# Denominators on 64 partitions: ones beside each head's values, and a key ring of four chunks

## The chip, the cores and the metric

The kernel runs on the eight cores of one Trainium2 chip, the same program on each core with one batch element per core: one prompt of 4,096 rows and one sample of 64 rows with a cache of 2,048. The cores don't talk to each other. The metric is the device time of the slowest core in microseconds; lower is better. A profile shows one execution on its slowest core. The engines are named as the profile names them: PE (TensorE), DVE (VectorE), ACT (ScalarE), POOL (GpSimd) and SP (SyncE, which here issues every DMA).

## The reference, cut to what matters

One trunk layer: a normalised and modulated input goes through one combined projection into a gMLP part and an attention part, both results go through one output projection, and a SwiGLU feed-forward follows. The part that the change touches is the attention of eight heads:

```python
def attend(q, k, v, q_pos, k_pos):
    s = jnp.einsum('bqhd,bkhd->bhqk', q, k).astype(jnp.float32) * SCALE
    mask = (k_pos[None, :] // CHUNK) <= (q_pos[:, None] // CHUNK)
    s = jnp.where(mask[None, None], s, jnp.finfo(jnp.float32).min)
    p = jax.nn.softmax(s, axis=-1).astype(v.dtype)
    return jnp.einsum('bhqk,bkhd->bqhd', p, v)

# x: 4096 x 1024 and 64 x 1024 per core; 8 heads, q and k of 96, v of 64
y_b = attention(q, k, v)
x = x + g1 * (jnp.concatenate([y_a, y_b], axis=-1) @ w['w_out'])
x = x + g2 * ((jax.nn.silu(gate) * up) @ w['w_ffn_out'])
```

The kernel computes exp(s) without a maximum, multiplies it with the values, and divides by the sum of the exp at the end. The sum is the denominator of this text.

## The kernel before, in words

The work goes in nine blocks: block 0 is the sample (64 rows), blocks 1 to 8 are the prompt in pieces of 512 rows. A block has three stages. First the gMLP projections (L1298, L1308). Then latents, queries, keys and values of its four tiles of 128 rows. Then attention, in units: a unit is two tiles of 128 keys against the 512 queries of one head. Block n has 2n units per head, so 16n in all. Into the second and third stage PE has the feed-forward of the block before woven in by a table of counts (L1250 is its first matrix with the gate, L1263 its second). Blocks 0 and 1 have no feed-forward to weave in; they carry the preparation of the weights instead (w_ada at L1176, w_ffn_out). Block 2 also converts w_ffn_in to bf16 piece by piece as it is loaded, through a ring of three (L1514 on ACT, L1516 on DVE). A last stage 9 holds the feed-forward of the sample and of block 8. Each block ends with the output projection: eight banks, each with four matmuls on the gMLP result (L1491), three on the first six heads (L1495), and then for all banks the last one on heads 6 and 7 (L1500). The first tile of weights of the next block's gMLP values (s_win_v) is loaded into the place of this block's output weights, so its load waits for L1500.

Attention keeps two tiles per chunk of 1,024 keys: KR (keys) and VT (values), a ring of NKR slots filled from s_k and s_v in device memory. The keys and values of the block itself lie in KO and at V_OWN. A head's values in VT take 65 columns per 128 keys: 64 values and a column of ones. PE multiplies them with the exp (L1457), so PSUM bank 4 gets 64 rows of results and, on partition 64, the denominators. At a head's end ACT copies the 65 partitions to OSB in RS (L1735). DVE takes the reciprocal of the one row in two halves (L2001). SP then issues a DMA that reads that row and writes it to 64 partitions (`R_R`, 128 KB for 512 queries), waiting first for `v_rec`. DVE multiplies OSB by it into VY (`stack`, L1987) some units later (`late`), waiting for the DMA. The semaphore `v_yb` counts the products; the output projection waits for six heads at L1495 and for eight at L1500. In block 1 two of four OSB buffers lie in KR, so the chunk loads of block 2 wait for all of block 1's products (`v_yb` 16).

Each engine has one stream of instructions in program order, with waits on semaphores. SP's stream is the order of the slots: for each slot first the broadcast of a head that ended, then the chunk loads (`KLOAD`, placed at the slot whose values matmul frees the ring's place), then the input loads, feed-forward weights, pieces and stores.

```python
    def osb(n, h):
        ...
            return KRf, h % 2 * TB, (2 + h % 2) * TB
        late = 2 * B.U + 1 if n < 2 else min(B.U + 1, 4)
```

Of the kernel before, what the change touches and what calls it, by code (L numbers as in the profile page):

```python
# [6 lines left out]
F32 = mybir.dt.float32  # L7
# [9 lines left out]
TB = 512  # L17
# [7 lines left out]
NKR = 6  # L25
# [221 lines left out]
V_OWN, V_RING = 0, 2080  # L247
# [98 lines left out]
ldc_bc0 ldc_bc1 g_ccb p_cT v_cT p_ckv a_cv v_cred_X g_crs v_ckn g_ckr p_ckT a_ckT st_c0 st_c1  # L346
# [10 lines left out]
mr0 mr1 mr2 kr0 kr1 kr2 kr3 kr4 kr5 bc0 bc1  # L357
# [3 lines left out]
def build_program():  # L361
# [50 lines left out]
    s_v = [dram(f"s_v{v}", [8 * 128, 2080], "Internal", BF16) for v in range(2)]  # L412
# [11 lines left out]
    VT = sb("VT", 2080 + NKR * 520, BF16)  # L424
# [9 lines left out]
    RS = sb("RS", 4096, F32)  # L434
# [6 lines left out]
    RSb = T(RS.h.bitcast(BF16), 8192)  # L441
# [8 lines left out]
    KRf = T(KR.h.bitcast(F32), NKR * 512)  # L450
# [65 lines left out]
    def unit(B, u):  # L516
# [37 lines left out]
    def heads(n):  # L554

        return 4 if n < 2 else 2

    def osb(n, h):

        if n == 0:  # L560
            return RS, R_OSB + h % 4 * 64, R_R + h % 4 * 64
        if n == 1 and h % 4 >= 2:
            return KRf, h % 2 * TB, (2 + h % 2) * TB
        return RS, R_OSB + h % 2 * TB, R_R + h % 2 * TB

    def bc(n, h):

        if n < 2:
            if h % 4 < 2:
                return S["bc%d" % (h % 4)], 16 * (2 * n + h // 4 + 1)  # L570
            return S["ldc_bc%d" % (h % 2)], 64 + 16 * (2 * n + h // 4 + 1)
        return S["bc%d" % (h % 2)], 16 * (4 + 4 * (n - 2) + h // 2 + 1)
# [68 lines left out]
    def sp_program(e):  # L641
# [1456 lines left out]
```

## Time and profile before

| | us |
|---|---|
| median of 3 runs | 2432.11 (2427.88 to 2540.74) |
| the profiled execution | 2428.66 |
| its span on the slowest core, core 1 | 2427.1 |
| spans of the eight cores | 2397.3 to 2427.1 |
| PE busy | 2101.5 (87% of the span) |
| DVE busy | 999.2 (41%) |
| ACT busy | 1058.3 (44%) |
| POOL busy | 526.2 (22%) |

The profiled execution lies 3.5 us under the median. The table is a mean over stages that differ: PE is busy for two thirds to three quarters of the time in blocks 0 to 2 and for over nine tenths from block 3 on. So a gain is to be looked for where PE waits, stage by stage: block 0's attention runs from about 165 to 254 us, block 1 from 254 to 431, block 2 to 714, block 3 to 940, block 4 to 1174, block 5 to 1421, block 6 to 1682, block 7 to 1958, block 8 to 2249, and the last stage to the end. The chain of waits, followed back from the last instruction, lies on PE for 65% of the span and on DMA for 12%.

### The profile page before, as it was taken

How to read it: one execution, taken by the hardware profiler on the slowest of the kernel's cores; microseconds unless marked ns; L12 is line 12 of the kernel's file. 1: busy time of each engine (PE TensorE's matmuls, PEld its weight loads, DVE VectorE, ACT ScalarE, POOL GpSimd, SP SyncE). 2: the span in 40 equal slices, each digit the busy share in tenths (PEclk: the TensorE clock that was granted, in tenths of full speed). 3: DMA queues.
4: the chain of work that ended last, by engine and by line, in shares of the span. 5: the costliest groups of instructions: out<-in, count | busy, mean ns of one | idle time of the engine just before them, and what ended most of it. 6: DMA issues, size and time to landing. Idle time of an engine off the chain costs nothing.

```text
span 2427.1 us, 35294 instructions; the slowest of 8 cores (2397.3 to 2427.1 us)
## 1 busy us (share of the span) xinstructions
PE 2101.5 (87%) x10769; PEld 984.0 (41%) x10769; DVE 999.2 (41%) x1493; ACT 1058.3 (44%) x1584; POOL 526.2 (22%) x846
## 2 busy tenths in 40 slices
PE   5665666766889999899989998999999998999698
PEld 1222322332335444444444444444444454444443
DVE  2424346353446444544454345433633344322332
ACT  1322232333424543465346544765367635766110
POOL 3421150150115011501250125011600124000001
PEclk9776768888999999999999999999999999999799
DMA  6999687699884766576657666667456563555854
GB/s 190 228 273 271 219 275 140 190 283 235 188 227 140 177 142 186 180 151 140 198 178 154 127 198 177 142 143 196 151 155 142 135 194 119 113 128 133 256 188 128
DMA packets 292759, 436.36 MB, mean 180 GB/s; under 512 B 67701, under 2 KB 217370, under 8 KB 288225
## 3 DMA queue, kind: packets, MB, share of 16 engines
q1 hardware_dynamic: 292578, 434.11, 67.3%
q8 instruction: 94, 1.54, 0.3%
q14 instruction: 87, 0.71, 0.1%
HBM read 356.32 MB, written 60.73 MB: 172 GB/s over the span
## 4 chain that ended last, share of the span: by engine, by line
PE 65%; DMA 12%; issue 7%; SPq 5%; DVE 4%; ACT 3%; POOL 3%; DVEq 0%; ACTq 0%; POOLq 0%
PE ps L1250 20%; PE ps L1263 10%; PE ps L1457 9%; PE ps L1446 8%; SPq L648 5%; DMA FR<-w_ffn_in 3%; DMA XE<-x_p 2%; PE ps L1308 2%; DMA RS<-RS 2%; PE ps L1176 2%; PE ps L1345 2%; DMA MR<-s_win_v 1%; PE ps L1491 1%; PE ps L1298 1%; PE ps L1352 1%
## 5 line engine op out<-in xcount | busy, mean ns | idle before, releaser
L1720 ACT ACTIVATE RS<-ps 128x1024 bf16<-128x1024 f32 (+2 forms) x600 | 570.8, 956 | 406.2 <-PE ps L1446 393.7
L1250 PE MATMUL ps<-H,FR 128*128 128x512 bf16 x2816 | 692.8, 385 | 27.0 <-DVE TG L1881 26.1
L1250 PEld LDWEIGHTS ps<-H,FR 128*128 128x128 bf16 x2816 | 272.2, 99 | 340.4 <-issue 54.9
L1457 PE MATMUL ps<-RS,VT 128*65 128x512 bf16 (+4 forms) x1288 | 336.9, 350 | 28.3 <-ACT RS L1735 24.1
L1263 PE MATMUL ps<-FR,AT 128*128 128x512 bf16 x1408 | 349.3, 378 | 3.4 <-DMA FR<-s_ffn_out 3.2
L1446 PE MATMUL ps<-QT,KR 96*128 96x512 bf16 (+1 forms) x1024 | 277.6, 362 | 32.1 <-ACT RS L1720 24.6
L2001 DVE RECIPROCAL RS<-RS 1x256 f32<-1x256 f32 (+1 forms) x136 | 207.1, 1554 | 210.5 <-ACT RS L1735 209.7
L1012 POOL TENSOR_SCALAR SM<-SM 128x1 f32<-128x1 f32 (+3 forms) x132 | 33.9, 256 | 948.6 <-ACT XN L1557 687.9
L1071 POOL TENSOR_TENSOR XB<-TH,XB 128x512 f32<-128x512 f32 (+1 forms) x66 | 83.6, 1266 | 610.1 <-DVE TH L1894 610.1
L1263 PEld LDWEIGHTS ps<-FR,AT 128*128 128x128 bf16 x1408 | 135.3, 97 | 163.5 <-issue 10.1
L1014 POOL TENSOR_TENSOR SM<-SM,CF 128x1 f32<-128x1 f32 (+3 forms) x132 | 189.8, 1438 | 19.6
L1457 PEld LDWEIGHTS ps<-RS,VT 128*65 128x65 bf16 (+1 forms) x1288 | 128.7, 114 | 156.3 <-issue 55.1
L1881 DVE SCALAR_TENSOR_TENSOR TG<-TH,ps 128x512 f32<-128x512 f32 (+1 forms) x198 | 124.8, 630 | 153.7 <-ACT TH L1608 151.9
L1608 ACT ACTIVATE TH<-ps 128x512 f32<-128x512 f32 (+1 forms) x198 | 109.4, 554 | 175.8 <-PE ps L1250 168.4
L1885 DVE TENSOR_TENSOR AT<-ps,TG 128x512 bf16<-128x512 f32 x176 | 121.8, 692 | 118.8 <-PE ps L1250 107.5
L1987 DVE TENSOR_TENSOR VY<-RS 64x512 bf16<-64x512 f32 (+1 forms) x68 | 42.8, 629 | 283.5 <-DMA RS<-RS 283.2
L1446 PEld LDWEIGHTS ps<-QT,KR 96*128 96x128 bf16 x1024 | 93.5, 101 | 147.8 <-issue 48.3
L1176 PE MATMUL ps<-SF,CF 128*2 128x512 f32 x192 | 103.6, 690 | 12.9 <-DMA SF<-w_ada 12.9
L1894 DVE TENSOR_TENSOR TH<-ps,H 128x512 f32<-128x512 f32 x64 | 44.2, 691 | 95.8 <-PE ps L1263 89.8
L1630 ACT ACTIVATE XN<-XB 128x1024 bf16<-128x1024 f32 x32 | 33.8, 1055 | 108.1 <-DVE XB L2025 107.9
L1704 ACT ACTIVATE KO<-ps 96x1024 bf16<-96x1024 bf16 (+1 forms) x33 | 33.2, 1006 | 103.8 <-PE ps L1422 103.8
L1308 PE MATMUL ps<-MR,HT 128*128 128x512 bf16 (+1 forms) x264 | 62.1, 395 | 16.9 <-DMA MR<-s_win_v 16.9
(182 smaller groups left out, 2109.7 us busy)
## 6 DMA issues: line engine op xcount, KB each, us to landing
FR<-s_ffn_in SPq DMA_DIRECT2D x176, 512.0 KB, 5.3
FR<-s_ffn_out SPq DMA_DIRECT2D x396, 128.0 KB, 3.8
SF<-w_ada SPq DMA_DIRECT2D x24, 1024.0 KB, 9.7
FR<-w_ffn_in SPq DMA_DIRECT2D x44, 512.0 KB, 7.0
KR<-s_k SPq DMA_DIRECT2D x112, 192.0 KB, 4.7
XE<-x_p SPq DMA_DIRECT2D x32, 512.0 KB, 6.9
XB<-x_p SPq DMA_DIRECT2D x32, 512.0 KB, 5.6
MR<-s_wout SPq DMA_DIRECT2D x16, 1024.0 KB, 6.7
```

What stands on the lines that cost most here:

```text
L648: e.dma_start(out=out, in_=in_).then_inc(sem, 16)
L1014: e.tensor_tensor(out=out, in0=x, in1=half, op=ALU.pow).then_inc(sem, 1)
L1176: ins = e.matmul(PS[5 + half](0, 2, 0, (1, 512)), lhsT=CF(0, 128, C_SC + (2 * x + c) * 2, (1, 2)), rhs=sf(l, c * 1024 + half * 512, (1, 51 ...
L1250: ins = e.matmul(PS[F.bank(b)](0, 128, 0, (1, fb.NQ)), lhsT=FR(0, 128, u * 512 + kc * 256 + part * 128, (1, 128)), rhs=h2_of(fb, kc), star ...
L1263: ins = e.matmul(PS[F.bank(b)](0, fb.rows, 0, (1, 512)), lhsT=at_of(fb, j, tt * fb.rows, fb.rows), rhs=FR(0, 128, u * 512, (1, 512)), star ...
L1308: ins = e.matmul(PS[(4 + tt) % 5](0, rows, 0, (1, 512)), lhsT=HT(0, 128, kc * TB + tt * rows, (1, rows)), rhs=MR(0, 128, w + kc * 512, (1, ...
L1446: ins = e.matmul(PS[k](0, rk, col % 512 + c0, (1, NQ - c0)), lhsT=buf(0, kp, ko, (1, rk)), rhs=QT(0, kp, h * TB + c0, (1, NQ - c0)), start ...
L1457: ins = e.matmul(PS[4](0, 65, c0, (1, NQ - c0)), lhsT=VT(0, rk, vo, (1, 65)), rhs=RSb(0, rk, pb + col + c0, (1, NQ - c0)), start=(w == 0 a ...
L1720: e.activation(out=RSb(0, rk, pb + off, *dims), in_=PS[2 * (u % 2)](0, rk, off, *dims), func=AF.Exp, scale=SCALE).then_inc(S["a_exp"], 1)
L1881: e.scalar_tensor_tensor(out=TG(0, 128, 0, (1, fb.NQ)), in0=TH(0, 128, (i % 2) * TB, (1, fb.NQ)), scalar=1.0, in1=PS[F.bank(b)](0, 128, 0, ...
L1885: e.tensor_tensor(out=at_of(fb, i, 0, fb.NQ), in0=PS[F.bank(b + 1)](0, 128, 0, (1, fb.NQ)), in1=TG(0, 128, 0, (1, fb.NQ)), op=ALU.mult).th ...
L2001: e.reciprocal(out=den, in_=den).then_inc(S["v_rec"], 1)
```

## The change

Every head's values get 64 columns of ones in place of one, so a tile of VT is 128 columns wide: 64 values, 64 ones. The values matmul then has 128 columns of weights and writes 128 partitions: results on 0 to 63 and the denominator 64 times on 64 to 127. ACT copies 128 partitions to OSB, DVE takes the reciprocal of 64 partitions, reading from 64 to 127 and writing to 0 to 63, and multiplies at once. The broadcasts and their semaphores are gone, and so are the buffers in KR and the wait for `v_yb` ahead of chunk loads. OSB has two buffers in all blocks, and the reciprocals have one. To make room, the ring has four chunks (6 before), and RS is shorter. s_v is 4,096 columns wide (2,080 before), so value loads and stores move about twice the bytes, in as many packets.

```diff
-NKR = 6
+NKR = 4
-V_OWN, V_RING = 0, 2080
+V_OWN, V_RING = 0, 4096
-    s_v = [dram(f"s_v{v}", [8 * 128, 2080], "Internal", BF16) for v in range(2)]
+    s_v = [dram(f"s_v{v}", [8 * 128, 4096], "Internal", BF16) for v in range(2)]
-    VT = sb("VT", 2080 + NKR * 520, BF16)
+    VT = sb("VT", 4096 + NKR * 1024, BF16)
-    RS = sb("RS", 4096, F32)
+    RS = sb("RS", 3584, F32)
@@ kv_load
                 q.wait_ge(S["st_own"], 32 * (B.n - 1))
-                q.wait_ge(S["v_yb"], 16)
-            ld(VT(0, 128, V_RING + sl * 520, (1, w // 128 * 65)), s_v[B.v].d(h * 128 * 2080 + c_ * 520, (2080, 128), (1, w // 128 * 65)), KR_S[sl])
+            ld(VT(0, 128, V_RING + sl * 1024, (1, w)), s_v[B.v].d(h * 128 * 4096 + c_ * 1024, (4096, 128), (1, w)), KR_S[sl])
@@ the stream of SP, at the slots of attention
-                if B and F.p3(0) <= s:
-                    k = s - F.p3(0)
-                    for x in ((k,) if k < B.K else (B.K, B.K + 1)):
-                        h = head_end(B, x - (1 if n < 2 else 2))
-                        if h is not None:
-                            buf, o, r = osb(n, h)
-                            q.wait_ge(S["v_rec"], 2 * (8 * n + h + 1))
-                            q.wait_ge(S["v_yb"], 8 * n + h - heads(n) + 1)
-                            ld(buf(0, 64, r, (1, B.NQ)), buf(64, 1, o, (0, 64), (1, B.NQ)), bc(n, h)[0])
@@ POOL, once
-        e.memset(VT(0, 128, 64, (65, 80), (1, 1)), 1.0)
+        e.memset(VT(0, 128, 64, (128, 64), (1, 64)), 1.0)
@@ PE, values
-                    ins = e.matmul(PS[4](0, 65, c0, (1, NQ - c0)), lhsT=VT(0, rk, vo, (1, 65)),
+                    ins = e.matmul(PS[4](0, 128, c0, (1, NQ - c0)), lhsT=VT(0, rk, vo, (1, 128)),
@@ ACT, a head's end
-                    q.wait_ge(S["v_yb"], 8 * n + h - heads(n) + 1)
+                    q.wait_ge(S["v_yb"], 8 * n + h - 1)
-                    e.activation(out=osb(n, h)[0](0, 65, osb(n, h)[1], (1, NQ)), in_=PS[4](0, 65, 0, (1, NQ)), func=AF.Copy).then_inc(S["a_osb"], 1)
+                    e.activation(out=RS(0, 128, osb(h), (1, NQ)), in_=PS[4](0, 128, 0, (1, NQ)), func=AF.Copy).then_inc(S["a_osb"], 1)
@@ DVE, normalise(k)
-                        den = osb(n, h)[0](64, 1, osb(n, h)[1] + part * w, (1, w))
                         q.wait_ge(S["a_osb"], 8 * n + h + 1)
-                        e.reciprocal(out=den, in_=den).then_inc(S["v_rec"], 1)
-                h = head_end(B, k - late)
-                if h is not None:
-                    stack(h)
+                        q.wait_ge(S["v_yb"], 8 * n + h)
+                        e.reciprocal(out=RS(0, 64, R_R + part * w, (1, w)), in_=RS(64, 64, osb(h) + part * w, (1, w))).then_inc(S["v_rec"], 1)
+                        if part:
+                            q.wait_ge(S["v_rec"], 2 * (8 * n + h + 1))
+                            e.tensor_tensor(out=VY(64 * (h % 2), 64, (h // 2) * TB, (1, NQ)), in0=RS(0, 64, osb(h), (1, NQ)),
+                                            in1=RS(0, 64, R_R, (1, NQ)), op=ALU.mult).then_inc(S["v_yb"], 1)
...
-            for k in range(B.K, B.K + late + 1):
-                normalise(k)
+            normalise(B.K)
```

Two places show how instructions move. The first is DVE at the end of block 2: the last three heads' reciprocals and products, up to the additions behind the output projection (L2025 before, L1989 now). TH is the scaled feed-forward result, HT the next block's input. Before:

```order
374 L1829 TENSOR_SCALAR HT<-HT,CF 128x512 x8
375 L1894 TENSOR_TENSOR TH<-ps,H 128x512
376 L2001 RECIPROCAL RS<-RS 1x256
377 L1987 TENSOR_TENSOR VY<-RS 64x512
378 L2001 RECIPROCAL RS<-RS 1x256
379 L1894 TENSOR_TENSOR TH<-ps,H 128x512 x2
380 L2001 RECIPROCAL RS<-RS 1x256
381 L1987 TENSOR_TENSOR VY<-RS 64x512
382 L2001 RECIPROCAL RS<-RS 1x256
383 L1987 TENSOR_TENSOR VY<-RS 64x512
384 L2025 TENSOR_TENSOR XB<-ps,XB 128x512 x8
```

Now:

```order
377 L1802 TENSOR_SCALAR HT<-HT,CF 128x512 x8
378 L1867 TENSOR_TENSOR TH<-ps,H 128x512
379 L1965 RECIPROCAL RS<-RS 64x256 x2
380 L1968 TENSOR_TENSOR VY<-RS 64x512
381 L1867 TENSOR_TENSOR TH<-ps,H 128x512 x2
382 L1965 RECIPROCAL RS<-RS 64x256 x2
383 L1968 TENSOR_TENSOR VY<-RS 64x512
384 L1989 TENSOR_TENSOR XB<-ps,XB 128x512 x8
```

Before, the product at 381 is that of head 6 and stands between the two halves of head 7's reciprocal; now each head's product follows its own reciprocals, and no product waits for a DMA.

The second is SP at the end of block 1, from the last slots' stores to the first load of the next block's weights. Before:

```order
194 L648 DMA KR<-KR 64x1x512
195 L648 DMA s_ffn_out<-SO 128x2x512 x2
196 L648 DMA KR<-KR 64x1x512
197 L648 DMA KR<-s_k 96x512
198 L648 DMA VT<-s_v 128x260
...
209 L648 DMA FR<-w_ffn_in 128x8x128 x5
210 L648 DMA s_ffn_in<-FR 128x2048
211 L648 DMA FR<-w_ffn_in 128x8x128
212 L648 DMA MR<-s_win_v 128x4096
```

Now:

```order
179 L631 DMA s_ffn_out<-SO 128x2x512 x2
180 L631 DMA KR<-s_k 96x512
181 L631 DMA VT<-s_v 128x512
...
188 L631 DMA FR<-w_ffn_in 128x8x128 x5
189 L631 DMA s_ffn_in<-FR 128x2048
190 L631 DMA FR<-w_ffn_in 128x8x128
191 L631 DMA MR<-s_win_v 128x4096
```

The two broadcasts (KR<-KR) are gone, and so is the wait for all products ahead of the chunk loads; of those there are four pairs in place of six, which the rows left out repeat.

## Rows read from the trace of the kernel before

**Rows 1.** Stretches: length, busy us by engine, then granted clock, DMA share, GB/s.
```profile
254.00:431.00 177.00, 118.02 (x495) 47.34 (x496) 81.53 (x108) 44.88 (x86) 45.61 (x72) 0.79 0.79 211
431.00:714.00 283.00, 213.24 (x1027) 98.74 (x1025) 128.19 (x182) 101.62 (x160) 57.85 (x92) 0.87 0.85 225
714.00:940.00 226.00, 210.68 (x1089) 101.31 (x1088) 109.74 (x156) 96.95 (x152) 57.00 (x92) 0.98 0.65 167
...
1958.00:2249.00 291.00, 277.65 (x1412) 132.95 (x1411) 103.27 (x144) 176.18 (x234) 55.18 (x86) 0.99 0.50 131
```

**Rows 2.** Waits of the whole span: who for whom, us in total, times, longest.
```profile
DVE VY L1987 <- DMA RS<-RS: 283.2, 53, 11.7
```

**Rows 3.** PE in order of time, ends of blocks 2, 3, 4: start, us, ..., idle before.
```profile
710.75 3.44 PE L1500 MATMUL ps<-MR,VY 128*128 128x512 bf16 x8 [5.98 <-DVE VY L1987]
...
936.92 3.57 PE L1500 MATMUL ps<-MR,VY 128*128 128x512 bf16 x8 [5.44 <-DVE VY L1987]
...
1172.76 1.89 PE L1500 MATMUL ps<-MR,VY 128*128 128x512 bf16 x8 [2.94 <-DVE VY L1987]
```

**Rows 4.** DVE in order of time, end of block 2: head 7's second half and product.
```profile
701.17 1.74 DVE L2001 RECIPROCAL RS<-RS 1x256 f32<-1x256 f32 x1
709.92 0.69 DVE L1987 TENSOR_TENSOR VY<-RS 64x512 bf16<-64x512 f32 x1 [7.00 <-DMA RS<-RS]
```

**Rows 5.** PE in order of time, end of block 1 and start of block 2.
```profile
416.48 1.44 PE L1495 MATMUL ps<-MR,VY 128*128 128x512 bf16 x3 [3.57 <-DVE VY L1987]
...
452.45 9.76 PE L1308 MATMUL ps<-MR,HT 128*128 128x512 bf16 x32 [14.04 <-DMA MR<-s_win_v]
```

**Rows 6.** SP's DMA issues in order of time, the same place.
```profile
412.31 0.90 SPq L648 DMA_DIRECT2D s_ffn_out<-SO  x2
...
428.57 11.62 SPq L648 DMA_DIRECT2D FR<-w_ffn_in  x5
...
442.91 1.40 SPq L648 DMA_DIRECT2D MR<-s_win_v  x1
```

**Rows 7.** DVE in order of time, the same place.
```profile
430.09 4.88 DVE L2025 TENSOR_TENSOR XB<-ps,XB 128x512 f32<-128x512 f32 x8 [7.37 <-PE ps L1500]
437.13 0.69 DVE L1516 CAST FR<-FR 128x1024 bf16<-128x1024 f32 x1 [2.16 <-DMA FR<-w_ffn_in]
```

**Rows 8.** PE in order of time, in block 1's attention.
```profile
396.89 0.93 PE L1457 MATMUL ps<-RS,VT 128*65 128x512 bf16 x2 [4.82 <-ACT RS L1735]
```

**Rows 9.** PE's waits from 590 to 640 us (block 2).
```profile
PE ps L1250 <- DVE TG L1881: 11.5, 4, 4.5
```

**Rows 10.** PE's waits from 714 to 940 us (block 3).
```profile
PE ps L1250 <- DVE TG L1881: 2.8, 3, 1.8
```

**Rows 11.** Groups by form, 714 to 2233 us: line, ..., count, busy us, mean ns, idle.
```profile
L1250 PE MATMUL ps<-H,FR 128*128 128x512 bf16 x2112 | 524.1, 382 | 5.3 <-DVE TG L1881 5.3
L1457 PE MATMUL ps<-RS,VT 128*65 128x512 bf16 x909 | 276.8, 381 | 11.2 <-ACT RS L1735 9.9 <-ACT RS L1720 0.6
```

**Rows 12.** Groups of DVE by form, whole span, same columns.
```profile
L2001 DVE RECIPROCAL RS<-RS 1x256 f32<-1x256 f32 x120 | 202.6, 1720 | 203.0 <-ACT RS L1735 202.4
L1885 DVE TENSOR_TENSOR AT<-ps,TG 128x512 bf16<-128x512 f32 x176 | 121.8, 692 | 118.8 <-PE ps L1250 107.5
L1987 DVE TENSOR_TENSOR VY<-RS 64x512 bf16<-64x512 f32 x60 | 41.0, 684 | 281.6 <-DMA RS<-RS 281.4
```

**Rows 13.** DMA issues: out<-in, count, KB each, median us to landing.
```profile
VT<-s_v SPq DMA_DIRECT2D x112, 130.0 KB, 5.0
...
RS<-RS SPq DMA_DIRECT2D x60, 128.0 KB, 6.5
s_k<-KO SPq DMA_DIRECT2D x9, 768.0 KB, 7.1
...
s_v<-VT SPq DMA_DIRECT2D x11, 520.0 KB, 9.4
```

**Rows 14.** A stretch with one broadcast in flight, the columns of rows 1.
```profile
2242.00:2244.00 2.00, 2.00 (x11) 0.88 (x9) 0.00 (x0) 0.00 (x0) 0.00 (x0) 1.00 0.87 27
```

More of the change, by code:

```diff
@@ L524, in unit @@
                 for s in range(8):
-                    out.append((KR, sl * 1024 + s * 128, V_RING + sl * 520 + s * 65, 128, 96, 0, s * 64))
+                    out.append((KR, sl * 1024 + s * 128, V_RING + sl * 1024 + s * 128, 128, 96, 0, s * 64))
             else:
-                out.append((KO, h * TB, V_OWN + h * 260, 64, 96, 0, 0))
+                out.append((KO, h * TB, V_OWN + h * 512, 64, 96, 0, 0))
         elif w < B.U - 2:
@@ L531, in unit @@
                 kl = 2 * (w % 4) + s
-                out.append((KR, sl * 1024 + kl * 128, V_RING + sl * 520 + kl * 65, 128, 96, 0, s * 512))
+                out.append((KR, sl * 1024 + kl * 128, V_RING + sl * 1024 + kl * 128, 128, 96, 0, s * 512))
         else:
@@ L535, in unit @@
                 r = 2 * (w - (B.U - 2)) + s
-                out.append((KO, h * TB + r * 128, V_OWN + h * 260 + r * 65, 128, 100, r * 128, s * 512))
+                out.append((KO, h * TB + r * 128, V_OWN + h * 512 + r * 128, 128, 100, r * 128, s * 512))
         return h, w, out
@@ L551, in tab_count, with osb @@
         return sum(1 for b in BL[:B.n] for x in range(b.NT) if x % 2 == t % 2) + t // 2 + 1
[L554 to L572, printed above, removed]
+    def osb(h):
+        return R_OSB + h % 2 * TB
     def sf(l, off, *dims):
@@ L876, in sp_program @@
                 q.wait_ge(S["a_cv"], 8 * g + 8)
-                ld(s_v[1].d(g * 260, (2080, 128), (128 * 2080, 8), (1, 260)), VT(0, 128, V_RING if g % 2 else V_OWN, (260, 8), (1, 260)), S["st_c%d" % (g % 2)])
+                ld(s_v[1].d(g * 512, (4096, 128), (128 * 4096, 8), (1, 512)), VT(0, 128, V_RING if g % 2 else V_OWN, (512, 8), (1, 512)), S["st_c%d" % (g % 2)])
             if i >= 6 and i % 4 == 2:
@@ L1575, in act_program @@
                 q.wait_ge(S["g_mask"], 3)
-                e.activation(out=VT(0, 128, (V_RING if j // 4 % 2 else V_OWN) + (j % 4) * 65, (260, 8), (1, 64)), in_=PS[2 + j % 2](0, 128, 0, (64, 8), (1, 64)),
+                e.activation(out=VT(0, 128, (V_RING if j // 4 % 2 else V_OWN) + (j % 4) * 128, (512, 8), (1, 64)), in_=PS[2 + j % 2](0, 128, 0, (64, 8), (1, 64)),
                              func=AF.Copy).then_inc(S["a_cv"], 1)
@@ L1699, in act_program @@
                     q.wait_ge(S["g_rsA"], idx + 1)
-                    e.activation(out=VT(0, rows, V_OWN + t * 65, (260, 8), (1, 64)), in_=PS[1](0, rows, 0, (64, 8), (1, 64)), func=AF.Copy,
+                    e.activation(out=VT(0, rows, V_OWN + t * 128, (512, 8), (1, 64)), in_=PS[1](0, rows, 0, (64, 8), (1, 64)), func=AF.Copy,
                                  scale=SM(0, rows, S_ST + ST_A + 7 * t + 5, (1, 1))).then_inc(S["a_V"], 1)
@@ L1981, in dve_program @@
                     bg(BGAT[(n, 1 + s)])
-            def stack(h):
-                q.wait_ge(*bc(n, h))
-                buf, o, r = osb(n, h)
-                e.tensor_tensor(out=VY(64 * (h % 2), 64, (h // 2) * TB, (1, NQ)), in0=buf(0, 64, o, (1, NQ)),
-                                in1=buf(0, 64, r, (1, NQ)), op=ALU.mult).then_inc(S["v_yb"], 1)
-            late = 2 * B.U + 1 if n < 2 else min(B.U + 1, 4)
             def normalise(k):
```

15 lines of the change are left out of this document (7 added, 8 removed).

## The prediction

> **What bounds the kernel now.** I read first the stretches of the blocks [rows 1]. The reader is to see two kernels in them. From 714 us on PE is busy for 93% of block 3 (210.68 of 226) and 95% of block 8 (277.65 of 291), at a granted clock of 0.98 to 0.99, with the DMA engines at 0.50 to 0.65. In blocks 1 and 2 PE is busy for 67% and 75% at 0.79 and 0.87 of the clock, and the DMA share is 0.79 and 0.85. So a wait taken away is worth something at the few places where PE stands still, and these are early. Then the waits of the whole span: DVE stood 283.2 us for the broadcasts [rows 2], which is the largest number that the change can touch. But DVE is busy for 41% of the span, and its idle time is worth nothing by itself. What counts is who waited behind it. For that I read PE in order of time: L1500 waited 5.98, 5.44 and 2.94 us for the last head's product at the ends of blocks 2, 3 and 4 [rows 3], L1495 3.57 us at the end of block 1 [rows 5], and behind blocks 5 to 8 there is no such wait. Under 15% of DVE's 283 us can reach PE.
>
> **The change, part by part.**
>
> *The values matmul with 128 columns.* 1,288 matmuls get full weights. With 65 columns one takes 381 ns, and the feed-forward's, with 128 columns and the same 512 moving, 382 [rows 11]. I take 0. Columns that are not moved cost nothing; both rows are from the same dense stretch.
>
> What 63 more active columns do to the clock has no row of its own. The nearest is that the feed-forward's 128-column matmuls, 2,112 of them, ran in blocks whose clock was 0.98 to 0.99 [rows 1, 11] with all eight cores at work, so I take no drop and keep a drop as a rival. The Trainium skill (TensorE: Matmul & The Clock Gate, Part 1) speaks against the change here: it says that with several cores of a die in dense matmuls a peak-current limiter lowers the clock, and that this depends on the data. By the rule the sum would be the last rival's; by the rows it is unchanged.
>
> *ACT and DVE.* ACT's copy has the same 512 elements per partition on 128 partitions in place of 65. DVE's reciprocals are the same in number and elements (1,720 ns for 256) on 64 partitions in place of one. No row has a reciprocal on more than one partition. Products on 64 partitions take 684 ns and on 128 692 [rows 12], so partitions cost nothing in a product, and I take 0 for both. If a reciprocal did cost more with partitions, the ends of blocks would show it first. The product itself only moves forward, from some units after the head's end to right behind its second reciprocal. That puts 0.7 us ahead of the next gate product there, where it used to stand behind a wait of 5 us, and it is covered by that time. POOL's memset of ones grows from 80 to 4,096 columns, before the first cache rows have landed: 0.
>
> *The ends of blocks 2, 3 and 4.* After block 2 head 7's second reciprocal began at 701.17, because the product of head 6 ahead of it waited for its broadcast; then came 1.74 us, the broadcast, and the product at 709.92 [rows 4]. Without broadcasts head 7's product is ready about 698, and PE, which came to L1500 at 710.75 - 5.98 = 704.8, finds it ready with 7 us in hand. So the waits go whole: 5.98 + 5.44 + 2.94 = 14.4 us. PE also fell to its lower clock in the first two: the eight matmuls took 3.44 and 3.57 us against 1.89 after block 4 [rows 3], that is 3.2 us more. Nothing else is late there: the next thing is the additions of L2025, which follow PE.
>
> *The end of block 1.* The 3.57 us before L1495 go [rows 5]: head 5's product no longer stands behind others. More is behind it. SP stood until 422 us for the last product before it could issue chunk loads and then w_ffn_in at 428.57 [rows 6]. Now it goes on at 412.3 + 0.9 with four pairs of chunk loads (8 issues of some 0.4 to 0.5 us) and reaches w_ffn_in before 418, so the pieces land before DVE has made its additions. These end at 430.09 + 4.88 = 435.0, or 431.4 with PE 3.57 earlier; the first cast was at 437.13, waiting for its piece [rows 7], and then runs at once. The load of s_win_v stands behind the second cast: 442.91 before, about 434 now, some 9 us earlier. PE waited 14.04 us for it [rows 5]. All of the 9 us (the 3.57 are in them) reach PE, as it still waits there. I take 9.0; the bounds are 3.6 (the load lands no sooner) and 17.6 (3.57 + 14.04).
>
> *Inside blocks 1 and 2.* A broadcast reads one partition: with one in flight and little else, the DMA engines were 0.87 busy and moved 27 GB/s [rows 14], and it took 6.5 us to land [rows 13]. Sixteen of them lie in blocks 1 and 2, ahead of loads on which ACT and PE wait. In block 1 PE waited 4.82 us for ACT, which waited for an input load [rows 8]; I take 4, between 0 and 6. In block 2 four gate products held PE for 11.5 us from 590 to 640 [rows 9], behind pieces of w_ffn_in; I take 3, between -3 and 11.5, since most of it is the loads themselves. In block 3 PE waited 2.8 us for gate products [rows 10], of which about 2.4 stand behind DVE's wait for a broadcast; I take 2.4.
>
> *Twice the bytes of values.* Up to 714 us this adds 6 stores of 0.52 MB, 16 chunk loads of 0.13 MB and 8 of 0.06 MB, 5.7 MB. At 225 GB/s [rows 1] that is 25 us of DMA time, if bytes set it and all of it is on the path. If packets set it, it is nothing, since their number stays. The store s_v<-VT (1,024 packets of 520 B) took 9.4 us, s_k<-KO (768 of 1,024 B) 7.1 [rows 13]: 9.2 ns per packet in both. I take it near the packet end, 1.5 us against the change, bounds 0 and 25. The Trainium skill (DMA: Bandwidth & Descriptors, Why small descriptors are slow) charges a descriptor its 32-byte beats and three more: 35 against 20 cycles, so by the page the store would grow to about 16 us (an estimate from it and the row); that would put the sum near the rival on bytes.
>
> *Four chunks in place of six.* A chunk's load may start when the values matmuls of the chunk four before it are done, and its first scores come ten units later. A unit holds four attention matmuls, 0.22 us each at least by L1500 [rows 3], so ten units are 9 us or more, woven-in work aside, and the loads land in 5.0 [rows 13]. I take 0 in blocks 3 to 8. In block 0 the units are shorter, and up to 2 us may be lost; that is in the bounds of the bytes.
>
> **The sum.** -14.4 - 3.2 - 9.0 - 4 - 3 - 2.4 + 1.5 = -34.5. The profiled execution took 2428.7, so 2394 us. It stood 3.5 us under the median of the runs shown; against that median the forecast is 1.6% less.
>
> **The rivals.** (a) *The freed DMA engines pay more.* If the broadcasts really held the queues of blocks 1 and 2, the upper bounds come in: 8.6 us more at the end of block 1, 2 in block 1, 8.5 in block 2, and some 5 us of input loads in block 0: 24 us more, 2370. For it speaks the share of 0.87 at 27 GB/s; against it that block 2 moved 225 GB/s on the whole, broadcasts and all. (b) *The bytes count.* The opening is DMA-bound, 25 us come back less what I took: 2394 + 23 = 2417. For it speaks the share of 0.85 in block 2; against it the two stores. (c) *Another wait takes the place.* PE reaches L1500 and the load of s_win_v, which can't start before it, is what comes next: the end of block 1 gives only its 3.6 and the interiors of blocks 1 and 2 nothing, 12.4 less: 2407. (d) *The wider matmuls cost clock: slower.* Blocks 3 to 8 are 1,535 us, 95% of it PE at 0.98 to 0.99. One point of clock there costs 1,535 x 0.95 x 0.01 / 0.99 = 14.7 us; the gain of 34.5 is gone at 2.4 points, and from 5.7 points it is slower by over 2%. At 0.93 it is 2394 + 88 = 2482. Against it speaks that the clock did not differ for the wide matmuls of the feed-forward, which are over twice as many. That the change doesn't do what it says is no rival: no broadcast is left in SP's stream.
>
> **How the numbers follow.** Forecast 0.53, (a) 0.18, (b) 0.11, (c) 0.14, (d) 0.04. The forecast's own range is 2382 to 2406, by the bounds of the small terms. With (b) and (c) and most of (a) the range is 2368 to 2420, which leaves out (d) and tails on both sides, 2 in 10. Two per cent, about what a measurement of this kernel can tell from no change, is 49 us: a time under 2383 is faster, over 2481 slower. Faster: (a) almost whole and a little of the forecast, 0.22. Slower: (d), 0.03. Within: 0.75.
>
> **What would show it.** Right: no wait before L1500 and L1495 at the ends of blocks 1 to 4, and eight matmuls in 1.9 us there; s_win_v issued 9 us earlier after block 1, and PE's wait for it near 9; DVE's waits for DMA almost gone while the length of block 8 stays at 291 us; reciprocals at 1.7 us; the wide values matmul at 0.38 us; the clock of blocks 3 to 8 at 0.98 or more. Wrong: a store of s_v well over 9.4 us, block 0 or the stretch before it longer by 5 us or more, a wait of PE for a chunk (KR), a reciprocal over 2 us, or a lower clock in the dense blocks.

## The result, and the profile after

The changed kernel takes 0.9874 of the time of the kernel before, with an interval of 0.983 to 0.992: 1.3% less. The profiled execution took 2394.77 us against 2428.66, 33.9 us less, where I had forecast 2394 and 34.5 less. The median over all four executions is 2441.35 us (2486.43 for the kernel before beside it), outside my range, because in two of the four of each kernel the cores of one die had a lower clock, for which the range made no allowance; ratios and times below are taken without such executions.

The stretches between the first last-head matmuls (L1473) of the blocks' ends, slowest core, core 3. The columns are those of [rows 1]; the three rows are blocks 1, 3 and 8:

```profile
252.00:424.00 172.00, 113.59 (x491) 45.94 (x490) 81.00 (x106) 45.05 (x86) 45.62 (x72) 0.81 0.73 229
...
693.00:914.00 221.00, 208.99 (x1093) 99.78 (x1091) 109.96 (x156) 97.12 (x152) 57.01 (x92) 0.98 0.59 177
...
1922.00:2215.00 293.00, 279.23 (x1418) 129.97 (x1417) 104.28 (x145) 176.38 (x234) 54.73 (x86) 0.99 0.45 138
```

Against [rows 1] the DMA share fell in each (0.79 to 0.73, 0.65 to 0.59, 0.50 to 0.45) while GB/s rose: the engines move more bytes in less time. Block 8 is no shorter and its clock is the same. PE in order of time on the same core, at the end of block 1 (the first matmuls on six heads, L1468, were L1495 before), at the start of block 2, and at the ends of blocks 2 and 4:

```profile
411.87 1.49 PE L1468 MATMUL ps<-MR,VY 128*128 128x512 bf16 x3
...
442.36 9.85 PE L1281 MATMUL ps<-MR,HT 128*128 128x512 bf16 x32 [9.47 <-DMA MR<-s_win_v]
...
693.11 1.89 PE L1473 MATMUL ps<-MR,VY 128*128 128x512 bf16 x8
...
1142.38 1.89 PE L1473 MATMUL ps<-MR,VY 128*128 128x512 bf16 x8
```

No wait stands before L1468 or L1473 any more, and after block 2 the eight matmuls take 1.89 us in place of 3.44 [rows 3]; after block 3 they take 1.89 on every core, in place of 3.57. The wait for s_win_v is 9.47 us in place of 14.04 [rows 5]. SP issued that load here:

```profile
432.93 1.79 SPq L631 DMA_DIRECT2D MR<-s_win_v  x1
```

That is 10.0 us earlier than before [rows 6], by the slowest core of each; on the mean of the eight cores it is 6.4 us (428.5 against 435.0). What the change added costs PE and DVE nothing. By form, DVE over the whole span, then PE and its weight loads from 700 to 2200 us:

```profile
L1965 DVE RECIPROCAL RS<-RS 64x256 f32<-64x256 f32 x128 | 216.0, 1722 | 220.1 <-ACT RS L1708 219.6
```

```profile
L1430 PE MATMUL ps<-RS,VT 128*128 128x512 bf16 x907 | 276.0, 381 | 11.5 <-ACT RS L1708 10.1 <-ACT RS L1693 0.6
...
L1430 PEld LDWEIGHTS ps<-RS,VT 128*128 128x128 bf16 x1048 | 97.2, 97 | 134.4 <-issue 32.9
```

A reciprocal on 64 partitions takes 1,722 ns and on one 1,720, a product 684 ns as before [rows 12]; a values matmul takes 381 ns either way [rows 11]. One new wait has come. PE's waits in block 0 (160 to 260 us):

```profile
PE ps L1419 <- DMA VT<-s_v: 26.3, 6, 10.2
```

The table sets the lengths side by side, each the median of the eight cores, from one L1500 (L1473) to the next; block 0 is from its first scores. The forecast's terms are sorted into the same stretches; a wait at a block's end falls to that block, and the eight matmuls behind it to the next.

| block | before | changed | difference | forecast |
|---|---|---|---|---|
| 0 | 84.3 | 88.2 | +3.9 | 0 to +1.5 |
| 1 | 178.9 | 169.4 | -9.5 | -7.6 |
| 2 | 277.3 | 263.7 | -13.6 | -14.4 |
| 3 | 224.1 | 215.4 | -8.7 | -9.4 |
| 4 | 235.8 | 229.2 | -6.6 | -4.6 |
| 5 | 246.4 | 244.8 | -1.6 | 0 |
| 6 to 8 | 828.1 | 828.7 | +0.6 | 0 |

### The profile page after: what moved, and what is told of

Its sections match the earlier page's. It is cut to its first block, busy times and chain, and to the rows that moved or that the text cites. A ratio compares the mean times of both kernels' runs of the same rounds, so it can differ in the third digit from the quotient of the medians.

```text
span 2393.1 us, 35158 instructions; the slowest of 8 cores (2368.3 to 2393.1 us)
## 1 busy us (share of the span) xinstructions
PE 2088.3 (87%) x10769; PEld 965.5 (40%) x10769; DVE 1000.9 (42%) x1493; ACT 1059.4 (44%) x1584; POOL 529.9 (22%) x846
## 4 chain that ended last, share of the span: by engine, by line
PE 72%; DMA 7%; issue 6%; SPq 4%; ACT 4%; DVE 3%; POOL 3%; DVEq 0%; ACTq 0%; POOLq 0%
PE ps L1223 21%; PE ps L1236 12%; PE ps L1430 9%; PE ps L1419 9%; SPq L631 3%; PE ps L1149 3%; PE ps L1281 3%; PE ps L1464 2%; DMA FR<-w_ffn_in 2%; PE ps L1271 2%; PE ps L1468 2%; PE ps L1318 2%; PE ps L1325 1%; ACT RS L1693 1%; DMA SF<-w_ada 1%
## 5 line engine op out<-in xcount | busy, mean ns | idle before, releaser
L1430 PE MATMUL ps<-RS,VT 128*128 128x512 bf16 (+4 forms) x1288 | 335.2, 348 | 25.8 <-ACT RS L1708 24.2
L1965 DVE RECIPROCAL RS<-RS 64x256 f32<-64x256 f32 (+1 forms) x144 | 220.5, 1566 | 237.1 <-ACT RS L1708 236.5
L1419 PE MATMUL ps<-QT,KR 96*128 96x512 bf16 (+1 forms) x1024 | 277.3, 362 | 47.8 <-DMA VT<-s_v 26.3
L1430 PEld LDWEIGHTS ps<-RS,VT 128*128 128x128 bf16 (+1 forms) x1288 | 113.2, 99 | 160.6 <-issue 53.5
L1281 PE MATMUL ps<-MR,HT 128*128 128x512 bf16 (+1 forms) x264 | 64.6, 407 | 13.6 <-DMA MR<-s_win_v 13.6
L1464 PE MATMUL ps<-MR,UY 128*128 128x512 bf16 (+1 forms) x264 | 69.8, 388 | 4.5 <-DVE CF L1747 4.4
```

What stands on the lines that cost most here:

```text
L1281: ins = e.matmul(PS[(4 + tt) % 5](0, rows, 0, (1, 512)), lhsT=HT(0, 128, kc * TB + tt * rows, (1, rows)), rhs=MR(0, 128, w + kc * 512, (1, ...
L1419: ins = e.matmul(PS[k](0, rk, col % 512 + c0, (1, NQ - c0)), lhsT=buf(0, kp, ko, (1, rk)), rhs=QT(0, kp, h * TB + c0, (1, NQ - c0)), start ...
L1430: ins = e.matmul(PS[4](0, 128, c0, (1, NQ - c0)), lhsT=VT(0, rk, vo, (1, 128)), rhs=RSb(0, rk, pb + col + c0, (1, NQ - c0)), start=(w == 0 ...
L1464: e.matmul(PS[i](0, rows, 0, (1, 512)), lhsT=UY(0, 128, g * TB + tt * rows, (1, rows)), rhs=MR(0, 128, oa + g * 1024 + half * 512, (1, 512 ...
L1965: e.reciprocal(out=RS(0, 64, R_R + part * w, (1, w)), in_=RS(64, 64, osb(h) + part * w, (1, w))).then_inc(S["v_rec"], 1)
```

## The experiments

They ask what the broadcasts cost besides DVE's waiting for them, what held SP at the end of block 1, what block 0 lost by, and whether 128 weight columns are free; two versions of the change are built from the answers. Block lengths are medians of the eight cores as in the table. The chips differ a little: on the second one, block 2 took about 270 us in every kernel that keeps the change. The kernel before was timed on each.

### What the broadcasts cost besides being waited for

```diff
+                if B and F.p3(0) <= s:
+                    k = s - F.p3(0)
+                    for x in ((k,) if k < B.K else (B.K, B.K + 1)):
+                        h = head_end(B, x - (1 if n < 2 else 2))
+                        if h is not None:
+                            q.wait_ge(S["v_rec"], 2 * (8 * n + h + 1))
+                            if n:
+                                q.wait_ge(S["dum"], 16 * (8 * n + h))
+                            w = 496 if n else 60
+                            ld(RS(0, 64, 3584 + (0 if n else 60 * h), (1, w)), IDX(0, 1, 0, (0, 64), (1, w)), S["dum"])
```

> The changed kernel with a DMA at each head's end, at the place in the stream of DMA issues and behind the same wait for the reciprocals as the broadcasts of the kernel before, that reads one partition of constants and writes it to 64 partitions of spare memory (496 columns of 4 B, 60 in block 0). Nobody waits for it but the next one of its kind. It tells what the broadcasts cost by their traffic and by SP's waiting, apart from DVE's waiting for them. Theory, by the terms of my forecast: the waits at the ends of blocks 2 to 4 (14.4 and 3.2 us) and block 3's 2.4 stay gone; the interiors of blocks 1 and 2 lose again what I put down to traffic (4 and 3 us) and some of the end of block 1: 5 to 12 us slower than the changed kernel, ratio to before 0.990 to 0.993. Rival (the broadcasts' traffic is nothing, all the gain was the waits): within 2 us of the changed kernel. Other rival (most of the gain was traffic): 20 us slower or more.

Measured: ratio to before 0.9963 (0.9941 to 0.9984). Blocks 0 to 5 took 88.6, 179.0, 268.6, 223.2, 233.3 and 250.7 us. So 9 us of the gain are left and 22 to 25 are gone, though DVE waits for no DMA: the size of the other rival (20 us or more), not the 5 to 12 us that I expected. What is left lies in block 2. Blocks 3 to 5 took 707.2 us together, against 706.3 before and 689.4 in the changed kernel, so there all of the gain is gone. No wait stands before the last-head matmuls; it has moved. The end of block 4, core 2, first SP's issues, then PE, then the stretch:

```profile
1157.65 0.47 SPq L632 DMA_DIRECT2D RS<-CB  x1
1158.28 0.47 SPq L632 DMA_DIRECT2D KR<-s_k  x1
...
1167.75 0.61 SPq L632 DMA_DIRECT2D MR<-s_win_v  x1
```

```profile
1165.23 1.89 PE L1484 MATMUL ps<-MR,VY 128*128 128x512 bf16 x8
...
1178.22 2.29 PE L1292 MATMUL ps<-MR,HT 128*128 128x512 bf16 x5 [4.19 <-DMA MR<-s_win_v]
```

```profile
1165.00:1178.00 13.00, 9.03 (x42) 3.92 (x40) 7.90 (x12) 7.60 (x13) 4.95 (x12) 0.96 1.01 302
```

SP stands for the head's reciprocals until 1157.65; only then come the four pairs of chunk loads for the next block, up to 1167, and s_win_v's load behind them meets DMA engines at a share of 1.01. In the changed kernel (slowest core, core 3) the chunk loads went out from 1131.78 to 1136.25, 6 us ahead of the last-head matmuls, s_win_v's at 1144.35, and PE found it there:

```profile
1151.02 7.07 PE L1281 MATMUL ps<-MR,HT 128*128 128x512 bf16 x32
```

The median landing of s_win_v's load was 5.2 us in the changed kernel and 7.2 in this one, on the slowest core of each. Over the eight cores PE waited for it 5.5, 2.5 and 4.9 us on the mean at the starts of blocks 3, 4 and 5, against 0.7, 0.1 and 0.0 in the changed kernel and 0.3, 0.1 and 1.0 before. Two more runs split this, and one more the count. In the first, shown against the run above, the DMA is left out and only SP's wait stays:

```diff
-                            if n:
-                                q.wait_ge(S["dum"], 16 * (8 * n + h))
-                            w = 496 if n else 60
-                            ld(RS(0, 64, 3584 + (0 if n else 60 * h), (1, w)), IDX(0, 1, 0, (0, 64), (1, w)), S["dum"])
```

> The run with broadcasts that nobody waits for was 1.2% slower than the changed kernel (ratio to before 0.996 against 0.987): block 1 took 179 us in place of 169, block 2 269 in place of 264, blocks 3, 4 and 5 took 223, 233 and 251 in place of 215, 229 and 245, with new waits of PE for s_win_v's load at their starts. This run keeps SP's waits for the reciprocals at each head's end and leaves the DMAs out. Theory (the transfer itself costs, in the DMA queues): block lengths as in the changed kernel, 169, 264, 215, 229, 245, ratio 0.987. Rival (what SP's standing delays behind it costs): block lengths as in the run with the DMAs, ratio 0.996.

Measured, of one execution: blocks 1 to 5 at 174.7, 271.1, 219.7, 229.5 and 243.7 us. The run with 65 weight columns (below), nearest to the changed kernel on this chip, had 170.8, 269.2, 216.5, 229.0 and 244.9. So SP's waits alone cost about 4 us in block 1, 2 in block 2 and 3 in block 3, and nothing after that, by one execution of each. Of the 4 us, 3 are one wait: SP stood for the last head of block 0 with s_win_u's load behind it, and PE waited 4.0 us for that on the mean (0.8 with 65 columns). Neither theory holds alone. No ratio stands for this run.

In the second the DMA is there for the last head only:

```diff
-                        if h is not None:
+                        if h == 7 and n:
```

> As the run with broadcasts that nobody waits for, but only for the last head of blocks 1 to 8 (8 in place of 72). Theory (the last head's broadcast lies in the queues in front of the load of s_win_v, issued some us behind it; the others in blocks 3 to 5 lie beside work and cost nothing): blocks 3, 4 and 5 stay at 223, 233 and 251 us, PE's wait for s_win_v at their starts at 5.5, 2.5 and 4.9 us, block 2 at 269 or little less; block 1 goes back to 170 to 172 us, since its loss came from the seven broadcasts inside it; ratio to before 0.992 to 0.993. Rival (the interior ones cost): blocks 3 to 5 at 215, 229, 245 and ratio 0.987 to 0.989.

Measured: ratio 0.9853 (0.9825 to 0.9881); blocks 1 to 5 at 169.2, 270.5, 218.2, 230.0 and 246.9 us. Beside the same neighbour that is about 2 us more in each of blocks 3 and 5, 1 in 2 and 4, and 1.6 less in block 1. My theory that the last head's transfer does it falls: it is 4 us in all, within the interval. And the others:

```diff
-                        if h is not None:
+                        if h is not None and h < 7:
```

> As the run with broadcasts that nobody waits for, without the last head's: 64 of 72 are left. With all 72, block 1 was 9.6 us longer than in the changed kernel, block 2 4.9, blocks 3, 4, 5 7.8, 4.1 and 5.9; with only the last heads' the blocks 3 to 5 were at 218, 230 and 247. Theory (a backlog at the block's end: broadcasts of the last two heads, the next block's chunk loads, then s_win_v): without the last one blocks 3 to 5 get back at least half, 219, 231 and 247, and block 1, whose loss lies inside it, stays at 176 us or more. Rival (the transfers inside the blocks do all of it): the lengths stay as with all 72.

> The changed kernel itself, unaltered, as the measure for the runs beside it on this chip: on another chip the kernel before took 0.5% longer and block 2 of all changed kernels 270 us in place of 264. Expected: blocks 0 to 5 (median over the cores) at 88, 170, 264 to 270, 216, 229, 245 us; ratio to before 0.984 to 0.991.

Measured: the changed kernel again 0.9862 (0.9809 to 0.9915), blocks 0 to 5 at 88.3, 169.1, 265.5, 215.4, 230.2, 245.0; with the first seven heads' transfers 0.9927 (0.9891 to 0.9964), blocks 1 to 5 at 172.5, 267.3, 219.9, 232.0, 247.4. The medians are 2401.3 and 2418.9 us, so these transfers with SP's waits for them cost 16 us (by the ratios) to 18 (63 transfers, as block 0's last is left out too). About half of the loss in blocks 3 to 5 came back without the last one, as expected; block 1 did not stay at 176. The parts, 16 to 18 and 4, make 20 to 22 of 22 to 25. How much of the first is packets and how much SP's waiting in the same places isn't separated.

### What held SP at the end of block 1

```diff
                 q.wait_ge(S["st_own"], 32 * (B.n - 1))
+                q.wait_ge(S["v_yb"], 16)
```

> The changed kernel with the wait of the chunk loads for all eight products of block 1 put back (v_yb 16). My forecast put the earlier load of s_win_v after block 1 down to SP not standing at that wait. In the trace the last product is at 414.9 on the core where SP comes to the wait at 412.9, so that the wait is 3 us now and 10 us before. Theory (what held SP was that the products were late behind their broadcasts, not the wait itself): nothing changes, PE's wait for s_win_v at the start of block 2 stays at 9.7 us on the mean of the cores, block 2 at 264 us, ratio 0.987. Rival (the wait as such): s_win_v 3 us or more later, block 2 at 267 us or more.

Measured: ratio 0.9856 (0.9803 to 0.9909) and PE's wait for s_win_v 9.7 us on the mean, as in the changed kernel. The profile is of a longer execution (2447.67 us, granted clock 0.91 to 0.93), so its block lengths aren't used. That agrees with the theory, but little was at stake. On the mean of the eight cores s_win_v went out 9.8 us behind the first last-head matmul in the kernel before, 8.9 in the changed one and 9.0 here. The load stands behind the second cast of a piece, and DVE comes to the casts behind its additions, which wait for these matmuls. So neither the late products nor the wait held this load by more than 0.9 us against PE; the run that takes it out from behind the casts (s_win_v early, further below) ends PE's wait.

### What block 0 lost by

```diff
+N0 = 6
-        return i % NKR, KR_S[i % NKR], 32 * (i // NKR + 1)
+        return sl, KR_S[sl], 32 * sum(1 for j in range(i + 1) if slot_of(j) == sl)
+    def slot_of(i):
+        return i % N0 if i < 16 else (i - 16) % NKR
+    def kvb(sl):
+        return (KR, sl * 1024, VT, V_RING + sl * 1024) if sl < NKR else (H2, (sl - NKR) * 2048, H2, (sl - NKR) * 2048 + 1024)
```

> The changed kernel with six chunk slots in block 0 alone: two more slots lie in H2, which nothing uses there; from block 1 on the ring has four as before, and every byte moved is the same. In the changed kernel block 0's attention (first scores to the last output projection matmul) took 82.7 to 91.6 us on the eight cores, median 88, against 84 before the change, and PE waited 26 to 28 us for value chunks. Theory (the ring of four is what block 0 lost by): the waits for chunks fall to 15 us or less and the stretch to 84 us; the whole is 4 us shorter, ratio to the kernel before 0.986. Rival (the DMA engines are full there, share 0.98, so that loads only change places): the waits move to w_ada's loads or stay, the stretch stays at 88 and the time within 1 us of the changed kernel.

Measured: ratio 0.9877 (0.983 to 0.9924), and block 0 took 90.7 us, no less than with four slots. The wait for chunks is gone and others stand in its place. PE's waits in block 0:

```profile
PE ps L1165 <- DMA SF<-w_ada: 13.1, 3, 6.2
PE ps L1435 <- ACT RS L1709: 12.7, 3, 10.5
```

and from 180 to 250 us the DMA share is 0.99 (0.91 before the change, 0.98 in the changed kernel), with the columns of [rows 1]:

```profile
180.00:250.00 70.00, 38.31 (x230) 14.60 (x229) 27.24 (x29) 14.88 (x35) 7.48 (x12) 0.66 0.99 263
```

The theory falls and the rival holds: the ring's depth only chooses what PE waits for. The other half of the question, the bytes:

```diff
-            ld(VT(0, 128, V_RING + sl * 1024, (1, w)), s_v[B.v].d(h * 128 * 4096 + c_ * 1024, (4096, 128), (1, w)), KR_S[sl])
+            ld(VT(0, 128, V_RING + sl * 1024, (1, w // 2)), s_v[B.v].d(h * 128 * 4096 + c_ * 512, (4096, 128), (1, w // 2)), KR_S[sl])
```

> The changed kernel with half of the value columns left out of every store and load (packets of 512 B in the stores, 1,024 B in the chunk loads, as many as before), ring of four; the results are those of wrong values, the work on every engine is the same. It leaves out 5.7 MB up to the end of block 2. Theory (packets set the time, bytes hardly): block 0's attention gets 0 to 2 us shorter, blocks 1 and 2 stay at 170 and 265 us, in all 0 to 3 us. Rival (bytes count where the DMA engines are full): at the opening's 225 to 280 GB/s the 5.7 MB are 20 to 25 us of DMA time, of which block 0 holds 2 MB, 7 us: its attention falls from 88 to about 82 us and block 2 by some us more; in all 8 to 15 us.

Measured: ratio 0.9809 (0.9792 to 0.9826), times within 0.5 us of 2387.4. Block 0 took 83.4 us, 4.8 less than with all bytes, blocks 2 and 3 1.1 and 0.8 less. The rival holds: the bytes cost 7 us by the blocks and up to 14 by the times: the median is 2401.1 for the run with six slots, beside this one on the same chip, and 2401.3 for the changed kernel on another. The stores, median to landing:

```profile
s_v<-VT SPq DMA_DIRECT2D x11, 512.0 KB, 6.3
```

It was 9.4 us with packets of 520 B [rows 13], it is 7.5 us with 1,024 B in the changed kernel, and 6.3 with 512 B, all with 1,024 packets. So the longest landings are those of 520 B. A part of these 9.4 us can be other traffic, as the store of the keys beside it, which the change leaves alone, went from 7.1 to 5.6 us too. But the second and third store of cached values, long before the first broadcast, took 9.5 and 9.9 us (median of the cores) against 5.5 and 5.0. Whether the 8 B over do it or the places where such packets start isn't told apart.

### A version without the bytes

The columns of four key tiles are interleaved, so that the weights are 128 columns four apart, and the ones behind them are never moved:

```diff
-        e.memset(VT(0, 128, 64, (128, 64), (1, 64)), 1.0)
+        e.memset(VT(0, 128, 256, (512, 16), (1, 256)), 1.0)
-                    ins = e.matmul(PS[4](0, 128, c0, (1, NQ - c0)), lhsT=VT(0, rk, vo, (1, 128)),
+                    ins = e.matmul(PS[4](0, 128, c0, (1, NQ - c0)), lhsT=VT(0, rk, vo, (4, 128)),
-                    e.activation(out=VT(0, rows, V_OWN + t * 128, (512, 8), (1, 64)), in_=PS[1](0, rows, 0, (64, 8), (1, 64)), func=AF.Copy,
+                    e.activation(out=VT(0, rows, V_OWN + t, (512, 8), (4, 64)), in_=PS[1](0, rows, 0, (64, 8), (1, 64)), func=AF.Copy,
-            ld(VT(0, 128, V_RING + sl * 1024, (1, w)), s_v[B.v].d(h * 128 * 4096 + c_ * 1024, (4096, 128), (1, w)), KR_S[sl])
+            ld(VT(0, 128, V_RING + sl * 1024, (512, w // 512), (1, 256)), s_v[B.v].d(h * 128 * 2048 + c_ * 512, (2048, 128), (256, w // 512), (1, 256)), KR_S[sl])
```

> The changed kernel with the columns of four key tiles interleaved: 256 columns of values, column c of tile t at 4c+t, then 256 columns of ones, and the weights of a values matmul are 128 columns four apart. Only the values are stored and loaded (2,048 columns of s_v per head in place of 4,096); a chunk's load writes two runs of 512 B per partition, 256 packets in place of 128. The result is the same. Theory (weights are loaded beside the matmul before them, so their stride costs nothing, and the saved bytes help the full opening): values matmuls stay at 0.38 us, weight loads at 0.10 to 0.11 us, total 3 to 10 us less than the changed kernel, as in the run with half the bytes. Rival (a strided weight load is slow): weight loads of 0.2 us or more, the values matmul longer by what sticks out; each 10 ns on 1,288 of them is 13 us. Second rival: twice the packets cost what the bytes save, time the same.

> The kernel with interleaved values and ones once more, beside the changed kernel on the same chip. Expected from its first run: block 0's attention 5 to 6 us shorter than in the changed kernel, the others equal within 1 us; 4 to 8 us less in all, ratio to before about 0.984. Rival: what its first run gained was chance of the chip, less than 2 us.

Measured: 0.984 (0.9814 to 0.9867), and the second time 0.9828 (0.976 to 0.9896). Block 0 took 82.4 and 86.4 us, block 2 262.5 and 262.6. By form, weight loads of PE from 700 to 2200 us, then ACT:

```profile
L1430 PEld LDWEIGHTS ps<-RS,VT 128*128 128x128 bf16 x1052 | 113.3, 114 | 127.6 <-issue 33.9
```

```profile
L1673 ACT ACTIVATE VT<-ps,SM 128x512 bf16<-128x512 f32 x32 | 44.8, 1400 | 0.0
```

A strided weight load takes 114 ns in place of 97, hidden behind matmuls (383 ns, 2 more than in the changed kernel). ACT's write four elements apart takes twice its time, 1,400 ns in place of 683, and no block from 3 to 8 got longer by more than 1 us. On the same chip beside the changed kernel its executions were 2387.5, 2388.8 and 2402.8 us against 2400.2 to 2402.9. Of the 5 to 6 us expected in block 0 only 1.9 came there, and 2.9 in block 2.

Then PE's wait for s_win_v at the start of block 2, which the change had left:

```diff
+            if B and n:
+                main_load(n, "wv")
             if n == PF:
                 for x in CONV[-1]:
                     piece_done(x)
             if B:
                 if n:
-                    main_load(n, "wv")
                     main_load(n, "wq")
```

> The kernel with interleaved values and ones, and at the start of block 2 the load of s_win_v issued ahead of the conversion's pieces in place of behind two of them. PE waited 9.5 us for it there, since SP stood for the cast that frees the pieces' ring. Theory: the load starts 6 to 7 us sooner (right behind the last output projection matmul), PE's wait falls to about 3 us, and the 32 matmuls behind it run at the full clock for 2 us less; the pieces come 3 us later, which costs up to 2 us of waits for gate products: block 2 5 to 8 us shorter, ratio to before about 0.981. Rival (the DMA engines are the bound of block 2, share 0.78): PE's waits for gate products take it back, block 2 within 2 us of the interleaved kernel.

Measured: 0.9806 (0.9734 to 0.9878), executions of 2386.4 and 2388.8 us, block 2 at 257.5 us, as the theory had it: 5.1 less than in the interleaved kernel and 8.0 less than in the changed one. On the slowest core SP issued the load at 427.31 us. PE at the start of block 2:

```profile
435.23 7.07 PE L1282 MATMUL ps<-MR,HT 128*128 128x512 bf16 x32 [1.10 <-DMA MR<-s_win_v]
...
451.31 2.08 PE L1326 MATMUL ps<-MR,HT 128*128 128x288 bf16 x8 [4.70 <-DMA MR<-s_wukv]
```

The wait is 0.1 us on the mean of the cores (9.5 in the interleaved kernel), and 1.6 us of it are given back behind it, for s_wukv, 4.7 on this core. By its interval this version takes 1.2 to 2.7% less than the kernel before; that it is faster than the interleaved one rests on block 2's length, as the intervals overlap.

### Whether 128 weight columns are free

```diff
-                    ins = e.matmul(PS[4](0, 128, c0, (1, NQ - c0)), lhsT=VT(0, rk, vo, (1, 128)),
+                    ins = e.matmul(PS[4](0, 65, c0, (1, NQ - c0)), lhsT=VT(0, rk, vo, (1, 65)),
```

> The changed kernel with 65 columns of weights in the values matmul, as before the change, all else as in it (denominators of partitions 65 to 127 are then whatever the bank held, so the results are wrong). It tells what 128 columns cost against 65. Theory (nothing): values matmuls 381 ns, weight loads 110 ns in place of 97, clock of blocks 3 to 8 at 0.98 to 0.99, time within 0.2% of the changed kernel. Rival (63 more active columns cost clock): the clock of blocks 3 to 8 higher by 0.01 or more and 10 us or more less.

Measured: ratio 0.9876 (0.9808 to 0.9943), blocks 6, 7 and 8 at 260.1, 274.9 and 294.5 us against 260.1, 274.9 and 293.7. By form, 714 to 2200 us:

```profile
L1430 PE MATMUL ps<-RS,VT 128*65 128x512 bf16 x882 | 267.1, 380 | 10.9 <-ACT RS L1708 9.6 <-ACT RS L1693 0.6
```

```profile
L1430 PEld LDWEIGHTS ps<-RS,VT 128*65 128x65 bf16 x1020 | 107.7, 111 | 123.1 <-issue 30.1
```

The granted clock of that stretch is 0.99 with either width. The theory holds: the wider matmul is free here, in time and in clock.

## Why the sum came near, and where its steps missed

The sum was 34.5 us and the profiled executions lie 33.9 apart. The nearness is luck: two terms were off by several us each, one step priced the wrong cause, and gains that no term held made up for them.

*No wait before L1500 and L1495.* Right in the changed kernel. The waits before L1500 were 5.2, 4.2 and 3.1 us on the mean of the cores and are zero. But I priced them as what DVE's waiting costs, and this is the step that missed: with the transfers kept and no one waiting, blocks 3 to 5 took 707.2 us where they had taken 706.3, so at their ends nothing of these terms came. Over the whole kernel 9 us came, with the 7 to 14 us of the bytes already taken off. Two costs lay over each other at a block's end, the wait for the last product and the backlog in front of s_win_v's load, and the first hid the second: PE waited for s_win_v 0.3, 0.1 and 1.0 us before, and 5.5, 2.5 and 4.9 once only the first was gone. Rival (c) named this mechanism, another wait takes the place; at the ends of blocks 2 to 4 it did not come, because the transfers were gone too.

*The end of block 1.* This term was mis-sized: 9.0 us, where 4.5 came on the mean of the cores. The wait before L1495 went, 3.6 us, but the wait for s_win_v fell only from 10.6 to 9.7, where I had taken 5.4. I had read core 1, which waited 14.0 us before, while core 3, say, waited 9.4; between the slowest cores it is 3.57 + 4.57 = 8.1. The step that failed took SP's wait for the last product for what held this load. Behind the first last-head matmul the load went out 9.8 us before and 8.9 now, because it stands behind the casts, and DVE reaches these only behind its additions: on core 3 of the changed kernel these ran from 424.58 to 429.46 us, the two casts followed at 429.38 without a wait, and the load went out at 432.93. Here rival (c) had it nearly right: only its 3.6.

*The transfers inside the blocks.* I took 4 + 3 us in blocks 1 and 2. PE's waits for ACT's copy of a head fell in block 1 from 11.2 to 8.3 us, and those for gate products in block 2 from 16.9 to 12.9, which is 6.9 together. Past block 3's 2.4 us I took nothing. The runs show 16 to 18 us for 63 transfers and SP's waits for them, a part of it in blocks 3, 4 and 5 (4.5, 1.8 and 2.4). Blocks 1 and 2 gave 23.1 us where the terms make 22.0, although the end of block 1 fell short: PE's waits in them fell by 17.8 us on the mean of the cores, and some 4 us are no waits. The granted clock of block 1 rose from 0.78 to 0.80; what else is in them isn't split.

*The clock behind a wait.* I counted the eight matmuls (3.2 us). Behind the wait at the end of block 3 the 32 matmuls of L1298 ran slow too: 8.22 us on core 1, 7.1 to 8.4 on others, and 7.07 now. That and another 0.7 us of gate waits make block 4's -6.6 in place of -4.6. The row of PE, of the kernel before, in order of time:

```profile
940.28 8.22 PE L1298 MATMUL ps<-HT,MR 128*128 128x512 bf16 x32
```

*The bytes.* The other term that was mis-sized: 1.5 us, measured 7 to 14. I judged by two stores that packets set the time, but one of them had packets of 520 B, and the two are issued one behind the other, so that their landings aren't independent. The page on DMA descriptors that I weighed (the Trainium skill, DMA: Bandwidth & Descriptors, Why small descriptors are slow) would by my estimate have made the doubled store 16 us; it took 7.5, less than before, so the trace does not agree with it here. Doubling from 512 to 1,024 B cost 1.2 us on 6.3. Rival (b) had the mechanism, full DMA engines in block 0, with a price of 23 us.

*The ring of four.* 0 to 2 us in block 0 by my bounds. PE waits 28.5 us for chunks there, on the mean of the cores, and yet six slots win nothing and half of the bytes win 4.8, so the 3.9 us belong to the bytes. In blocks 3 to 8 no wait for a chunk came.

*Wider weights, reciprocals, clock.* Right: 381 ns, 1,722 ns, 0.98 to 0.99. The limiter that the Trainium skill (TensorE: Matmul & The Clock Gate, Part 1) warns of did not show in these dense stretches, at either width.

## What to carry to other kernels

A wait that ends a stage can lie over a second one, a queue that is behind; take the wait out and leave the traffic, and it comes back at the next load, here all of it in blocks 3 to 5. Price the two by their maximum, and test by keeping the transfer with nobody waiting. Read a wait on all cores before it becomes a term: the slowest core's 14.0 us stood for a mean of 10.6. Where the DMA engines are full, count bytes as well as packets, and don't look at which load the engine waits for: a deeper ring only changed its name here.

## What the runs showed of the hardware

Stores of 1,024 packets landed in 9.4 us with 520 B each, 6.3 with 512 B and 7.5 with 1,024 B (medians of 11, slowest core). ACT writing bf16 four elements apart took 1,400 ns for 512 elements per partition in place of 683; a weight load with the same stride took 114 ns in place of 97. A weight load of 65 columns took longer (111 ns) than one of 128 (97). A reciprocal of 256 elements per partition took 1,722 ns on 64 partitions and 1,720 on one. Reading 2 KB of one partition into 64 partitions, 64 times and with nobody waiting for it, together with the waits of SP that go with it, took 1% of a kernel whose DMA share was 0.57 to 0.59 in blocks 3 to 5.
